# The last tile's last down projection in parts of 216 and 128 columns, with the closing norm of the last part rearranged

**Profile.** One profiled execution on the slowest core, in us unless ns is written; L12 is line 12 of the kernel. 1 busy time (PEld: TensorE's weight loads), 2 busy tenths in 40 slices (PEclk: granted clock), 3 DMA queues, 4 the chain that ended last, 5 costly groups with the idle time before them and its releaser, 6 DMA issues.

```text
span 1784.9 us, 36776 instructions; the slowest of 8 cores (1777.4 to 1784.9 us)
## 1 busy us (share of the span) xinstructions
PE 1741.0 (98%) x13809; PEld 1183.8 (66%) x13809; DVE 803.8 (45%) x1679; ACT 680.7 (38%) x1377; POOL 116.7 (7%) x224
## 2 busy tenths in 40 slices
PE   5999999999999999999999999999999999999997
PEld 2666666666677666776667666666666666666665
DVE  3223643222375646645646645674572222522225
ACT  4312222111166666676676622332241111311112
POOL 0000200000010000000000000000000000000000
PEclk9999999999999999999999999999999999999999
DMA  7844655457864452451651884685456574675732
GB/s 166 178 83 89 133 113 110 84 97 140 151 145 96 97 117 73 97 121 56 113 117 55 189 164 93 119 202 127 95 100 125 98 141 95 154 152 97 137 63 95
DMA packets 61803, 208.77 MB, mean 117 GB/s; under 512 B 7744, under 2 KB 29760, under 8 KB 59712
## 3 DMA queue, kind: packets, MB, share of 16 engines
q0 software_dynamic: 27648, 113.26, 38.9%
q1 hardware_dynamic: 33840, 93.14, 17.4%
q10 hardware_dynamic: 144, 0.03, 0.0%
HBM read 289.42 MB, written 74.22 MB: 204 GB/s over the span
## 4 chain that ended last, share of the span: by engine, by line
PE 89%; DVE 4%; issue 2%; DMA 2%; ACT 2%; DVEq 0%; SPq 0%; ACTq 0%; POOLq 0%
PE ps L703 88%; DVE xr L722 2%; DMA xr<-x_in 2%; DVE ht L726 1%; DMA wr<-cs_att 1%; DVE fw L722 0%; ACT fw L707 0%; ACT xr L707 0%; DVE fw L1291 0%; ACT fw L709 0%; ACT fw L1289 0%; DVE xr L726 0%; ACT fw L731 0%; PE ps L1308 0%; DVE xr L716 0%
## 5 line engine op out<-in xcount | busy, mean ns | idle before, releaser
L703 PE MATMUL ps<-ht,wr 128*128 128x342 bf16 (+7 forms) x6912 | 1142.8, 313 | 6.2 <-DVE ht L726 4.1
L703 PEld LDWEIGHTS ps<-ht,wr 128*128 128x128 bf16 x6912 | 660.5, 98 | 343.2 <-issue 11.6
L707 ACT ACTIVATE fw<-ps 128x342 f32<-128x342 f32 (+3 forms) x472 | 223.1, 476 | 637.2 <-PE ps L703 633.0
L703 PE MATMUL ps<-ar,wr 128*128 128x342 bf16 (+2 forms) x2652 | 406.3, 308 | 0.7 <-DVE fw L722 0.7
L703 PEld LDWEIGHTS ps<-ar,wr 128*128 128x128 bf16 x2652 | 258.8, 98 | 126.7 <-issue 1.0
L722 DVE TENSOR_TENSOR ar<-ps,fw 128x342 bf16<-128x342 f32 (+3 forms) x288 | 150.5, 527 | 426.0 <-PE ps L703 416.2
L703 PE MATMUL ps<-wr,ht 128*128 128x128 bf16 (+1 forms) x2080 | 196.0, 221 | 0.0
L731 ACT ACTIVATE fw<-xr 128x342 f32<-128x342 f32 (+4 forms) x170 | 80.9, 487 | 298.8 <-DVE xr L726 244.2
L703 PEld LDWEIGHTS ps<-wr,ht 128*128 128x128 bf16 (+1 forms) x2080 | 154.5, 114 | 25.8 <-issue 2.9
L722 DVE TENSOR_TENSOR fw<-fw 128x342 f32<-128x342 f32 (+5 forms) x231 | 123.9, 542 | 63.2 <-ACT fw L731 55.0
L703 PE MATMUL ps<-xr 128*128 128x128 bf16 (+3 forms) x1236 | 134.0, 227 | 2.5 <-DVE xr L716 1.6
(11 more groups left out here) (117 smaller groups left out, 769.7 us busy)
## 6 DMA issues: line engine op xcount, KB each, us to landing
wr<-w_gu POOLq DMA_DIRECT2D x88, 512.0 KB, 5.7
wr<-w_dn POOLq DMA_DIRECT2D x30, 704.0 KB, 7.4
wr<-w_mg POOLq DMA_DIRECT2D x16, 768.0 KB, 7.6
wr<-w_qkv POOLq DMA_DIRECT2D x12, 768.0 KB, 11.3
wr<-w_mg POOLq DMA_DIRECT2D x16, 384.0 KB, 7.6
xd_scratch<-xr SPq DMA_DIRECT2D x32, 171.0 KB, 4.5
xr<-xd_scratch SPq DMA_DIRECT2D x4, 1368.0 KB, 13.8
y_out<-xr SPq DMA_DIRECT2D x16, 342.0 KB, 5.2
```

What stands on the lines that cost most here:

```text
L703: P.op(PE, lambda e: e.matmul(o(), lhsT=l(), rhs=r(), start=start, stop=stop, skip_group_check=True), reads=rd, writes=wr)
L707: P.op(ACT, lambda e: e.activation(out=o(), in_=i(), func=func, scale=scale), reads=rd, writes=wr, lead=lead)
```

**Starting point.**

| what | value |
| --- | --- |
| time, median of 3 runs | 1786.31 us (1785.95 to 1787.09) |
| the profiled execution: its time, and its span on the slowest core | 1786.51 us, 1784.9 us |
| spans of the 8 cores | 1777.4 to 1784.9 us |
| PE (TensorE matmul) busy | 1741.0 us, 98% |
| PEld (weight load) busy | 1183.8 us, 66% |
| DVE (VectorE) busy | 803.8 us, 45% |
| ACT (ScalarE) busy | 680.7 us, 38% |
| chain that ended last: PE, DVE, DMA, ACT | 89%, 4%, 2%, 2% |
| granted TensorE clock, mean of core 5 | 0.995 |

**Task.**

```python
def rmsnorm(x, g):
    xf = x.astype(jnp.float32)
    y = xf * lax.rsqrt(jnp.mean(xf * xf, axis=-1, keepdims=True) + EPS)
    return (y * g.astype(jnp.float32)).astype(x.dtype)

def half_ffn(x, g, w_gate, w_up, w_down):
    h = rmsnorm(x, g)
    return (jax.nn.silu(h @ w_gate) * (h @ w_up)) @ w_down
...
xp = xp + 0.5 * half_ffn(xp, *ffn2)       # xs (sample tokens) likewise
y_prompt = rmsnorm(xp, g_final)           # y_sample likewise
```

**Modification.** Tile 5's last down projection is done in two passes over its columns: columns 0 to 215 for all eight output chunks, then columns 216 to 343 for all eight. Each part has its own sum of squares, its own matmul with ones, its own Ln and Exp and its own output. The first part ends as before, with eight products, and goes out in two DMAs whose rows are 216 columns long. In the second part the squares of chunks 0 to 6 are added in f32 and summed by a matmul with ones into PSUM, and the square of chunk 7 is written as bf16 and summed by a second matmul with ones into the same bank; ScalarE multiplies every chunk by g before the reciprocal root is known; after it VectorE makes two products of 4 x 128 columns each, and these go out in two DMAs to an output tensor of their own.

```diff
+NE = 128
...
+    y_end = dout("y_end", [128, 8 * NE])
...
+        def sq_to(self, pb, src, dsrc, start, stop):
+            n = self.n
+            q = fw.new()
+            v = lambda: q.t[:, 0:256].bitcast(BF16)[:, 0:n]
+            square(v, lambda: src, [dsrc], [q.d], self.engs)
+            mm(lambda: pb.t[:, 0:n], lambda: ones_b[:, :], v, start, stop, [q.d, dob], [pb.d])
+
+        def add_to(self, pb, src, dsrc, last, start, stop):
+            n = self.n
+            q = fw.new()
+            square(lambda: q.t[:, 0:n], lambda: src, [dsrc], [q.d], self.engs)
+            if self.acc is None:
+                self.acc = q
+                return
+            a = self.acc
+            if not last:
+                tt(lambda: a.t[:, 0:n], lambda: a.t[:, 0:n], lambda: q.t[:, 0:n], ALU.add, [q.d, a.d], [a.d], engs=(DVE,))
+                return
+            ob = fw.new()
+            v = lambda: ob.t[:, 0:256].bitcast(BF16)[:, 0:n]
+            tt(v, lambda: a.t[:, 0:n], lambda: q.t[:, 0:n], ALU.add, [a.d, q.d], [ob.d])
+            mm(lambda: pb.t[:, 0:n], lambda: ones_b[:, :], v, start, stop, [ob.d, dob], [pb.d])
+
     def hslice(ti):
         return lambda c: ht[:, c, TOFF[ti]:TOFF[ti] + TW[ti]]
 
...
         actf(lambda: sg.t[:, 0:n], lambda: pg.t[:, 0:n], AF.Silu, [pg.d], [sg.d])
         tt(lambda: act[:, j, off:off + n], lambda: pu.t[:, 0:n], lambda: sg.t[:, 0:n], ALU.mult, [pu.d, sg.d], [dact[si][j]])
 
-    def down_mm(wb, si, ti, off, dact):
-        n = TW[ti]
+    def down_mm(wb, si, ti, off, dact, n=None):
+        n = n or TW[ti]
         pd = ps.new()
         for j in range(NJ):
             mm(lambda: pd.t[:, 0:n], lambda j=j: wb.t[:, j * 128:(j + 1) * 128], lambda j=j: act[:, j, off:off + n],
...
                 if pb is not None:
                     finish(ti, pb)
         si, ti = tiles[2]
+        n1 = TW[ti] - NE
+        parts = []
+        for c0, n in ((0, n1), (n1, NE)):
+            dd = [Dep() for _ in range(8)]
+            P.alias(dd, dx[ti])
+            parts.append((c0, n, dd))
+        c0, n, dd = parts[0]
+        ss = SumSq(n)
         for dp in range(8):
-            pb = down_one(wbs[dp], dp, si, ti, TOFF[ti] - HOFF[half], dact, sss[ti], False)
+            pb = end_down(wbs[dp], dp, si, ti, c0, n, dd, ss.add, dact, half)
             if pb is not None:
-                finish(ti, pb)
+                end_finish(ti, c0, n, dd, pb)
+        c0, n, dd = parts[1]
+        ss = SumSq(n)
+        pb = ps.new()
+        for dp in range(8):
+            if dp < 7:
+                p7 = end_down(wbs[dp], dp, si, ti, c0, n, dd, lambda x, d, last, dp=dp: ss.add_to(pb, x, d, dp == 6, True, False), dact, half)
+            else:
+                end_down(wbs[dp], dp, si, ti, c0, n, dd, lambda x, d, last: ss.sq_to(pb, x, d, False, True), dact, half)
+            v = lambda dp=dp: xc(ti, dp)[:, c0:c0 + n]
+            g = gfi[:, dp:dp + 1]
+            P.flex({ACT: lambda e, v=v, g=g: e.activation(out=v(), in_=v(), func=AF.Copy, scale=g)}, reads=[dd[dp], dvec], writes=[dd[dp]])
+        end_last(ti, c0, n, dd, pb)
+
+    def end_down(wb, dp, si, ti, c0, n, dd, add, dact, half):
+        pd = down_mm(wb, si, ti, TOFF[ti] - HOFF[half] + c0, dact, n)
+        xv = lambda: xc(ti, dp)[:, c0:c0 + n]
+        stt(xv, lambda: pd.t[:, 0:n], 0.5, xv, ALU.mult, ALU.add, [pd.d, dd[dp]], [dd[dp]])
+        return add(xv(), dd[dp], dp == 7)
+
+    def end_finish(ti, c0, n, dd, pb):
+        rs = rstd(pb, n, 1024.0, [])
+        for c in range(8):
+            xv = lambda c=c: xc(ti, c)[:, c0:c0 + n]
+            stt(xv, xv, gfi[:, c:c + 1], lambda: rs.t[:, 0:n], ALU.mult, ALU.mult, [dd[c], rs.d, dvec], [dd[c]])
+        x3 = xr[:, ti * XW:ti * XW + 8 * TW[ti]].rearrange("p (c n) -> p c n", c=8)
+        y3 = y_out[ti, :, 0:8 * TW[ti]].rearrange("p (c n) -> p c n", c=8)
+        for q in range(2):
+            do = Dep()
+            P.dma(SP, lambda e, q=q: e.dma_start(out=y3[:, 4 * q:4 * q + 4, c0:c0 + n], in_=x3[:, 4 * q:4 * q + 4, c0:c0 + n]),
+                  reads=dd[4 * q:4 * q + 4], writes=[do], lane="out")
+            outs.append(do)
+
+    def end_last(ti, c0, n, dd, pb):
+        rs = rstd(pb, n, 1024.0, [])
+        x3 = xr[:, ti * XW:ti * XW + 8 * TW[ti]].rearrange("p (c n) -> p c n", c=8)
+        yv = ht[:, :, :].rearrange("p c n -> p (c n)")[:, 2 * NJ * 128:2 * NJ * 128 + 16 * n].bitcast(F32)
+        for q in range(2):
+            do, dq = Dep(), Dep()
+            P.alias([dq], [x for t in dh for x in t])
+            tt(lambda q=q: yv[:, q * 4 * n:(q + 1) * 4 * n].rearrange("p (c n) -> p c n", c=4), lambda q=q: x3[:, 4 * q:4 * q + 4, c0:c0 + n],
+               lambda: rs.t[:, 0:n].unsqueeze(1).to_broadcast([128, 4, n]), ALU.mult, dd[4 * q:4 * q + 4] + [rs.d], [dq])
+            P.dma(SP, lambda e, q=q: e.dma_start(out=y_end[:, q * 4 * n:(q + 1) * 4 * n], in_=yv[:, q * 4 * n:(q + 1) * 4 * n]),
+                  reads=[dq], writes=[do], lane="out")
+            outs.append(do)
 
     ffn1()
 
```

More of the change, by code:

```diff
@@ L1687, in _assemble @@
     cat = lambda k: np.stack([np.asarray(R[i][k], dtype=np.float32) for i in range(ncore)], axis=0)
-    y = cat("y_out")
+    y = np.array(cat("y_out"))
+    n1 = TW[5] - NE
+    y[:, 5, :, 0:8 * TW[5]].reshape(ncore, 128, 8, TW[5])[:, :, :, n1:] = cat("y_end").reshape(ncore, 128, 8, NE)
     full = np.concatenate([y[:, t, :, 0:8 * TW[t]].reshape(ncore, 128, 8, TW[t]).transpose(0, 3, 2, 1).reshape(ncore, TW[t], D) for t in range(6)], axis=1)
```

**After the run.** Change in run time: -0.25%.

The changed kernel takes 1782.77 us (median), the kernel before, timed beside it, 1786.6 us. The ratio is 0.9975, with a 95% interval from 0.9968 to 0.9982: 4.5 us less, 3.2 to 5.7. The two medians differ by 3.8 us, which lies in that interval too. Some executions of either kernel, in which the cores of one die show a lower granted clock, took up to 2026 us; the ratios here leave them out. The forecast was 1783.8 us, with 1781.9 to 1785.7 as its range.

A forecast was written before the change was run, and what follows sets the result against it. TensorE is busy 98% of the span, and the change acts where it has just gone idle. About 4.0 us off the end and 1.5 us added TensorE time give -2.5 us: 1783.8 us, range 1781.9 to 1785.7.

The forecast's parts named there:

- The main cause: After the last projection matmul: with 128 columns left, the chain to the last product takes 3.6 us, not 7.6; about 4.0 removed.
- TensorE's price: Tile 5's last down projection: 176 pairs at 154 ns instead of 146 cost 1.4 us more, extra sums with ones 0.1 us.
- The DMA tail: After the last product: stays at 3.3 us, with fewer bytes outstanding and the first part's output gone earlier.
- The room on the other engines: During the second part: VectorE and ScalarE get 1.36 us per chunk for operations of some 0.3 us; first part's products fit.
- the outcome held most likely: Whole kernel: time within 0.2% of the kernel before, chance 0.70.
- where 0.23 stood: Whole kernel: faster than the kernel before by over 0.2%, chance 0.23.
- The way to the other side: TensorE's queue: early sums wait for VectorE, weight loads hold 216-column matmuls over 100 ns; 1788 us; slower by over 0.2%: 0.07.

**Why the prediction was right, and where it was off.**

**The main cause is as forecast.** What came after the last projection matmul has to be waited for by everything, and it was cut from 7.61 us to 3.42 us (forecast: from 7.6 to 3.6, a gain of 4.0; measured 4.19). The chain is add, square, sum, Ln, Exp, products; each step works on only 128 of the 344 columns behind that matmul (Ln 0.55 to 0.37 us, Exp 0.49 to 0.31), one addition is gone, and the products fell from 3.99 us to 1.29, eight being made two.

**Which half of the change does it.** With the split into 216 and 128 columns alone, the stretch from tile 5's first matmul to the end of the span took 34.50 us instead of 36.84, 2.34 less. With the rearranged end alone (squares summed in PSUM, g ahead, two products), on 344 columns, it took 36.84 us, nothing less: the chain was 1.51 us shorter, but behind it, with two DMAs of 688 KB, the tail grew from 3.26 to 4.62 us. Both together took 33.07 us, 3.77 less. Behind the split the rearrangement is worth 1.43 us: its DMAs are then 256 KB each, land in 2.1 us (3.2 us for the large ones), and the tail stays at 3.1 us. That the size of the DMAs makes the longer tail is argued; no run changed it alone. The spans of all eight cores, averaged over the executions compared, say the same: 1782.1 us before, 1781.9 with the rearranged end alone, 1779.6 with the split alone, 1778.2 with both.

**The term that was mis-sized: TensorE's price.** The prediction said that a pair of matmuls of 216 and 128 columns costs 154 ns where one of 344 cost 146, in all 1.5 us on the path. It measured 92.3 + 55.8 = 148 ns a pair, and the whole projection took 0.54 us longer: 176 x 2.3 ns = 0.40, and 0.10 for the first part's sum, which stands among the matmuls. The 92 ns were right by luck: a straight line through the two paces that it read, 146 ns for 344 columns and 62 for 128, gives 96 ns, and what gives 92 is the columns' share of 146, which the prediction found too low for 128. The 62 ns for 128 columns were read from attention's value projections. There the 128x128 weights are token columns of `ht` (the normalized input), read at a step of 1, 4 or 16, by how far apart the tokens are that the head group looks at; down projections read theirs contiguously. With a step of 16 put into the second part and nothing else changed, the weight load went from 98 to 148 ns, the pace from 55.8 to 62.3 ns, and the projection took 1.13 us more. The trace of before had the answer as well. Another stretch of value projections reads, in the timeline of PE:

```profile
604.45 1.73 PE L703 MATMUL ps<-wr,ht 128*128 128x128 bf16 x28
```

That is (1.73 - 0.22)/27 = 55.9 ns, against (1.90 - 0.22)/27 = 62.2 ns in the stretch that was used (28 such matmuls in 1.90 us). The shapes printed are the same, but the weight loads are not. The groups of PEld show it, first in the window of 645 to 649 us, then in that of 604.5 to 606.1 us (busy time, mean ns of one):

```profile
L703 PEld LDWEIGHTS ps<-wr,ht 128*128 128x128 bf16 x57 | 3.8, 136 | 0.2
...
L703 PEld LDWEIGHTS ps<-wr,ht 128*128 128x128 bf16 x27 | 1.6, 109 | 0.1
```

A row doesn't print its step. That the slower stretch has the step of 16 is inferred from its pace, which the run with that step reproduced, and its loads agree only in part: they last from 104 to 158 ns, while with the step of 16 in every matmul all lasted 143 to 156. Another, shorter stretch of value projections in the kernel before has both, loads of 149 ns and a pace of 63 ns:

```profile
773.15 1.04 PE L703 MATMUL ps<-wr,ht 128*128 128x128 bf16 x14
```

```profile
L703 PEld LDWEIGHTS ps<-wr,ht 128*128 128x128 bf16 x12 | 0.8, 149 | 0.1
```

The loads of the faster stretch last 97 to 118 ns, some of them longer than contiguous ones, at the same pace as these.

The Trainium skill (TensorE: Matmul & The Clock Gate, section "Wait — 56ns, not 53.3ns?") gives 55 to 56 ns between matmuls of 128 columns at the full clock. The contiguous second part agrees, with 55.8 ns; the mean granted clock of the changed kernel's cores is 0.996 to 0.998. The Trainium skill (SBUF — State Buffer, section "Door 1: The DMA port swizzle") says that SBUF is read by lines of 16 bytes, so that a step of up to 8 bf16 elements is free and a longer one is not. The runs agree for contiguous weights (98 ns) and for a step of 16 (148 ns); no run here varied the step in between.

**The DMA tail stayed.** It was forecast at 3.3 us and took 3.14. The first part's output did leave in time: its two DMAs were issued by 1770.9 us and landed within 4.9 us, before the first of the second part's was issued at 1777.2.

**The room on the other engines was smaller than said.** The prediction held that VectorE, with 1.36 us for each chunk of the second part, has room. It just had enough, and a chunk takes 1.23 us (22 x 55.8 ns). At 1767.88 it takes up the eight products of the first part, 2.92 us in a row, and the second part's additions wait:

```profile
1767.88 2.92 DVE L728 SCALAR_TENSOR_TENSOR xr<-xr,vec,fw 128x216 f32<-128x216 f32 x8 [0.52 <-ACT fw L709]
...
1770.73 0.28 DVE L724 TENSOR_TENSOR fw<-fw 128x128 f32<-128x128 f32 x1
1770.93 0.68 DVE L728 SCALAR_TENSOR_TENSOR xr<-ps,xr 128x128 f32<-128x128 f32 x3
```

Three additions are done at once at 1770.93. The changed kernel caught up exactly at the last chunk, whose addition starts at 1774.45, 0.11 us after its matmul. With the split alone it did not, and the addition came 0.29 us after. This cost the changed kernel nothing, but the reason given was too easy.

**In sum:** forecast -4.0 + 1.5 = -2.5 us; the traces show -4.19 + 0.54 - 0.12 = -3.77 us, and the timings -4.5 (3.2 to 5.7 less). The mechanism held, the gain was put a third too low, by 1.3 us, of which 1.0 is TensorE's term. So 1782.77 us lies in the range, but the outcome held most likely, a time within 0.2% of the kernel before (0.70), is not what the ratio shows: 0.25% less (0.18 to 0.32), which falls where 0.23 stood. The way to the other side that was named, weight loads holding the 216-column matmuls over 100 ns, did not come about (92 ns), nor did the added sums stall TensorE ahead of the last projection matmul. The timings' 0.7 us beyond the trace look like chance in when the slowest core reaches the last stage: the medians differ by 3.8 us, and the spans averaged over all eight cores by 3.9 (1782.1 us in a later batch of the kernel before, against 1778.2).

**What to carry to other kernels.**

At the end of a kernel, price only what stands behind the last matmul, per column, and leave as few columns there as TensorE can bear: 128 contiguous-weight columns still ran at 55.8 ns, so the cut cost 0.54 us and, with the closing norm rearranged, gave 4.19. A rearrangement that turns many products into few large ones must be judged together with the DMAs that it delays; on 344 columns it gained 1.51 us in the chain and lost 1.36 in the tail. Take a pace from rows whose operands are laid out like yours, not merely shaped like them.

**What was not expected of the hardware.**

- The step between weight columns shows in the pace of short matmuls. The groups print the same shape, but a 128x128 bf16 weight load took 148 ns at a step of 16 elements and 98 ns contiguous, and matmuls of 128 columns went at 62.3 instead of 55.8 ns.
- A 98 ns weight load does not hold back matmuls that follow each other every 55.8 ns, each with new weights: loads overlap each other as well as the matmuls (97 of them took 5.5 us together).
- Eight products of 128 columns from SBUF to SBUF took 2.19 us, while additions with one operand in PSUM followed each other at about 0.20 us (three in 0.68).
